# A two-layer trunk on one core: four ordinary tile pairs and 18 Strassen quads per SwiGLU input projection, with weight sums on GpSimd

## What was changed

The ordinary iterations go from three to two per layer (NR), and the quads from 16 to 18 (NQ). The order of evictions, parts, sums and copies on ScalarE and VectorE between the ordinary pairs and the first quad is new. The sums of quads 0 and 1 stay on VectorE; those of the third quad on are made by GpSimd, between its gates. The fourth sum has a semaphore of its own (raws_summed), on which the loads also wait.

```diff
-    NR = 3
+    NR = 2
     NQ = KF - 2 * NR
 # loads of the quads
                         if c % 2 == 0:
                             sp.wait_ge(prod_lo["d"], seen[c // 2])
+                            sp.wait_ge(raws_summed, seen[c // 2])
 # ScalarE, ffn_in
                 split_hi(n + 6)
                 split_hi(n + 7)
-                silu(name, 1, 0)
-                split_hi(n + 8)
-                silu(name, 1, 1)
                 act.wait_ge(comb_ready, C0 + 1)
                 part_hi_of(layer, 0, quarter(hn, 0, 0))
                 part_hi_of(layer, 1, quarter(hn, 0, 1))
-                split_hi(n + 9)
...
                 act.wait_ge(unit_done, seq(L0 - 3))
                 product_hi("a", 0, layer, 0)
                 product_hi("a", 0, layer, 1)
-                silu(name, 2, 1)
+                act.wait_ge(comb_ready, C0 + 2)
+                part_hi_of(layer, 2, sraw_of(0))
+                silu(name, 1, 0)
+                act.wait_ge(comb_ready, C0 + 3)
+                part_hi_of(layer, 3, sraw_of(1))
+                silu(name, 1, 1)
...
 # VectorE, quad_step
                 product_lo("b", q + 1, layer, i)
+                if q == 0:
+                    part_lo_of(layer, 6, sraw_of(2))
                 product_lo("d", q + 1, layer, i)
                 c22(q, layer, i)
-                if not out:
-                    sums_1_3(q + 2, layer, i)
                 c11(q + 1, layer, i)
                 if out:
                     split_lo(base[out], 512)
                 else:
                     product_lo("a", q + 2, layer, i)
-                    sums_2_4(q + 2, layer, i)
                 product_lo("c", q + 1, layer, i)
 # VectorE, ffn_in
                 ffn_evict(name, 1, 1, g0)
-                split_lo(n + 8)
-                combine(3, quarter(hn, 0, 0), ALU.subtract, quarter(hn, 1, 0))
                 part_lo_of(layer, 0, quarter(hn, 0, 0))
+                part_lo_of(layer, 1, quarter(hn, 0, 1))
+                sums_1_3(0, layer)
                 ffn_evict(name, 1, 2, g0)
...
                 sums_2_4(0, layer)
                 product_lo("a", 0, layer)
-                ffn_evict(name, 2, 1, g0)
+                part_lo_of(layer, 2, sraw_of(0))
                 product_lo("b", 0, layer)
-                ffn_evict(name, 2, 2, g0)
+                combine(3, quarter(hn, 0, 0), ALU.subtract, quarter(hn, 1, 0))
+                ffn_evict(name, 1, 3, g0)
+                part_lo_of(layer, 3, sraw_of(1))
+                product_lo("c", 0, layer)
+                product_lo("a", 1, layer)
+                part_lo_of(layer, 4, sraw_of(3))
+                c11(0, layer)
                 sums_1_3(1, layer)
-                product_lo("c", 0, layer)
+                part_lo_of(layer, 5, quarter(hn, 1, 1))
                 sums_2_4(1, layer)
...
                 product_lo("d", 0, layer)
-                part_lo_of(layer, 6, sraw_of(2))
 # GpSimd
+            def next_sums(name, layer, q, i):
+                Q = NQ * layer + q + 2
+                for unit in range(2):
+                    pool.wait_ge(landed[2 * q + unit],
+                                 i * 16 + 16 * landings(base[name] + 4 * NR + 2 * (q + 2) + unit))
+                pool.wait_ge(prod_lo["b"], i * 2 + (Q - 1))
+                pool.wait_ge(prod_lo["c"], i * 2 + (Q - 1))
+                pool.tensor_tensor(sums(q + 2, 0), raw(q, 0, 0), raw(q, 1, 0), ALU.add).then_inc(sum_ready, 1)
+                pool.tensor_tensor(sums(q + 2, 2), raw(q, 1, 0), raw(q, 1, 1), ALU.add).then_inc(sum_ready, 1)
+                pool.wait_ge(sum_ready, i * 6 + (3 * Q + 1))
+                pool.tensor_tensor(sums(q + 2, 1), sums(q + 2, 0), raw(q, 1, 1), ALU.add).then_inc(sum_ready, 1)
+                pool.wait_ge(sum_ready, i * 6 + (3 * Q + 3))
+                pool.tensor_tensor(sums(q + 2, 3), sums(q + 2, 1), raw(q, 0, 1), ALU.add).then_inc(raws_summed, 1)
...
             def ffn_gate(name, layer):
...
+                pool.wait_ge(part_lo, 7 * (layer + 1))
+                with pool.Fori(0, NQ // 2 - 1) as i:
+                    for q in range(2):
+                        next_sums(name, layer, q, i)
+                        quad_gate(layer, i * 2 + (NQ * layer + q + 1), i * 2 + (2 * NR + q))
+                for q in range(NQ - 2, NQ):
+                    quad_gate(layer, NQ * layer + q + 1, 2 * NR + q)
```

More of the change, by code:

```diff
@@ L306, in trunk_kernel @@
         part_hi, part_lo = sem("part_hi_ready"), sem("part_lo_ready")
-        sum_ready = sem("weight_sum_ready")
+        sum_ready, raws_summed = sem("weight_sum_ready"), sem("raw_weights_summed")
         prod_hi = {of: sem(f"product_weights_{of}_hi_ready") for of in "abcd"}
@@ L521, in out_phase @@
                             sp.wait_ge(prod_lo["d"], NQ * (LAYER[name] + 1) - 1 + j // 2)
+                            sp.wait_ge(raws_summed, NQ * (LAYER[name] + 1) - 1 + j // 2)
                         else:
@@ L1326, in product_hi @@
                 else:
-                    act.wait_ge(sum_ready, i * 8 + (4 * Q + (3 if of == "b" else 4)))
+                    if of == "b":
+                        act.wait_ge(sum_ready, i * 6 + (3 * Q + 3))
+                    else:
+                        act.wait_ge(raws_summed, i * 2 + (Q + 1))
                     src = sums(q, (2 if of == "c" else 0) + kh)
@@ L1431, in ffn_in @@
                 product_hi("c", 0, layer, 1)
+                copy_p1(0, layer)
+                product_hi("a", 1, layer, 0)
+                wait_product("P2", 0, layer)
+                product_hi("a", 1, layer, 1)
                 act.wait_ge(unit_done, seq(L0))
@@ L1434, in ffn_in @@
                 part_hi_of(layer, 4, sraw_of(3))
-                copy_p1(0, layer)
+                copy_q5(0, layer)
                 part_hi_of(layer, 5, quarter(hn, 1, 1))
-                product_hi("a", 1, layer, 0)
-                wait_product("P2", 0, layer)
-                product_hi("a", 1, layer, 1)
+                copy_u2(0, layer)
+                product_hi("d", 0, layer, 0)
+                part_hi_of(layer, 6, sraw_of(2))
                 silu_c11(0, layer)
[L1441 to L1444, removed]
                 quad_step(name, 0)
@@ L1900, in sums_2_4 @@
                 Q = NQ * layer + q
-                dve.wait_ge(sum_ready, i * 8 + (4 * Q + 1))
+                dve.wait_ge(sum_ready, i * 6 + (3 * Q + 1))
                 dve.tensor_tensor(sums(q, 1), sums(q, 0), raw(q, 1, 1), ALU.add).then_inc(sum_ready, 1)
-                dve.wait_ge(sum_ready, i * 8 + (4 * Q + 3))
-                dve.tensor_tensor(sums(q, 3), sums(q, 1), raw(q, 0, 1), ALU.add).then_inc(sum_ready, 1)
+                dve.wait_ge(sum_ready, i * 6 + (3 * Q + 3))
+                dve.tensor_tensor(sums(q, 3), sums(q, 1), raw(q, 0, 1), ALU.add).then_inc(raws_summed, 1)
             def tile_of(q, i):
@@ L2233, in _, with quad_gate @@
             u_body(GRP // 2 - 1, last=True)
+            def next_sums(name, layer, q, i):
[11 more added lines that the diff above has]
+                pool.tensor_tensor(sums(q + 2, 3), sums(q + 2, 1), raw(q, 0, 1), ALU.add).then_inc(raws_summed, 1)
+            def quad_gate(layer, count, tile):
+                pool.wait_ge(c21_act, count)
+                pool.wait_ge(c22_out, count)
+                pool.wait_ge(c12_out, count)
+                w = wtile(tile)
+                pool.tensor_tensor(w, w, up, ALU.mult).then_inc(quad_gated, 1)
             def ffn_gate(name, layer):
```

## What the kernel has to compute

```python
def swiglu(h, w_in, w_out):
    g, u = jnp.split(h @ w_in, 2, axis=-1)
    return (jax.nn.silu(g) * u) @ w_out

# trunk, per layer:
    x = x + rms_norm(m, g[1])                      # m: gMLP mixer or RG-LRU mixer
    f = swiglu(rms_norm(x, g[2]), ffn_w_in[li], ffn_w_out[li])
    x = x + rms_norm(f, g[3])
```

## Where the time went without the edit

| | |
|---|---|
| median of 3 runs | 1508.47 us (1508.04 to 1508.66) |
| profiled execution, its own time | 1508.73 us, span 1507.2 us |
| TensorE busy | 1498.5 us (99%), 10922 matmuls |
| VectorE busy | 968.6 us (64%) |
| ScalarE busy | 689.6 us (46%) |
| GpSimd busy | 214.2 us (14%) |
| granted TensorE clock, mean of the span | 1.0 of full speed |
| chain that ended last | TensorE 98%, VectorE 1% |

### One profiled run, no edit

How to read it: one execution, slowest core, us unless ns; L and a number is a source line. 1 busy time by engine, 2 the same in 40 slices (tenths; PEclk the granted TensorE clock), 3 DMA queues, 4 the chain that set the end, 5 groups by cost and what they waited for, 6 DMA issues and landing times.

```text
span 1507.2 us, 27754 instructions
## 1 busy us (share of the span) xinstructions
PE 1498.5 (99%) x10922; PEld 1481.2 (98%) x10922; DVE 968.6 (64%) x1350; ACT 689.6 (46%) x1131; POOL 214.2 (14%) x173
## 2 busy tenths in 40 slices
PE   9999999999999999999999999999999999999998
PEld 8999999999999999999999999999999999999998
DVE  6454577667344588777764438889588877755444
ACT  5244432324343444655553435286563555554433
POOL 0100033333000002121110000505002111210002
PEclk9999999999999999999999999999999999999999
DMA  7322232322222212423332323212222333333211
GB/s 242 106 74 72 76 110 79 96 86 90 82 84 84 84 44 71 112 83 111 84 110 83 95 68 94 85 44 91 87 60 85 84 96 99 83 99 98 82 60 68
DMA packets 171568, 133.55 MB, mean 89 GB/s; under 512 B 4920, under 2 KB 149584, under 8 KB 171348
## 3 DMA queue, kind: packets, MB, share of 16 engines
q1 hardware_dynamic: 169812, 128.30, 28.5%
q0 software_dynamic: 1664, 3.95, 1.0%
HBM read 128.92 MB, written 3.29 MB: 88 GB/s over the span
## 4 chain that ended last, share of the span: by engine, by line
PE 98%; DVE 1%; ACT 0%; DMA 0%; issue 0%; SPq 0%; POOLq 0%; POOL 0%; ACTq 0%
PE ps L568 97%; DVE hl L1875 0%; PE ps L634 0%; DMA wide<-in_x_prompt_dram 0%; ACT hh L1312 0%; DVE wlo L1887 0%; DVE yb L1812 0%; POOLq L81 0%; POOL xT L2293 0%; PE ps L1029 0%; PE ps L718 0%; DVE acc L1554 0%; DVE hl L1577 0%; ACT whi L1054 0%; DVE wide L1915 0%
## 5 line engine op out<-in xcount | busy, mean ns | idle before, releaser
L568 PE MATMUL ps<-hh,whi 128*128 128x288 f32 x2624 | 642.5, 297 | 0.0
L568 PE MATMUL ps<-hh,wlo 128*128 128x288 f32 x2624 | 637.5, 295 | 0.0
L568 PE MATMUL ps<-hl,whi 128*128 128x288 f32 x2624 | 637.5, 295 | 0.0
L568 PEld LDWEIGHTS ps<-hh,whi 128*128 128x128 f32 x2624 | 446.7, 188 | 2.2 <-DVE wlo L1537 0.2
L568 PEld LDWEIGHTS ps<-hh,wlo 128*128 128x128 f32 x2624 | 447.5, 188 | 0.0
L568 PEld LDWEIGHTS ps<-hl,whi 128*128 128x128 f32 x2624 | 447.4, 188 | 0.0
L1054 ACT ACTIVATE whi<-stage 128x1024 fp32r<-128x1024 f32 (+2 forms) x176 | 174.4, 999 | 377.8 <-PE ps L568 377.8
L1537 DVE TENSOR_TENSOR wlo<-stage,whi 128x1024 fp32r<-128x1024 f32 (+2 forms) x176 | 208.6, 1190 | 205.3 <-ACT whi L1054 205.0
L568 PE MATMUL ps<-eh,whi 128*128 128x288 f32 x512 | 151.6, 296 | 0.3 <-DVE wlo L1887 0.3
L568 PE MATMUL ps<-el,whi 128*128 128x288 f32 x512 | 151.1, 295 | 0.0
L568 PE MATMUL ps<-eh,wlo 128*128 128x288 f32 x512 | 150.6, 294 | 0.0
(11 more groups left out here) (201 smaller groups left out, 1562.7 us busy)
## 6 DMA issues: line engine op xcount, KB each, us to landing
stage<-in_ffn_w_in_dram SPq DMA_DIRECT2D x88, 512.0 KB, 4.0
stage<-in_ffn_w_out_dram SPq DMA_DIRECT2D x40, 512.0 KB, 3.9
stage<-in_gm_w_in_dram SPq DMA_DIRECT2D x32, 384.0 KB, 3.5
stage<-in_gm_w_in_dram SPq DMA_DIRECT2D x24, 512.0 KB, 3.8
stage<-in_gm_w_out_dram SPq DMA_DIRECT2D x24, 512.0 KB, 3.8
stage<-in_rg_w_in_dram SPq DMA_DIRECT2D x16, 512.0 KB, 3.8
stage<-in_rg_w_out_dram SPq DMA_DIRECT2D x8, 512.0 KB, 3.9
wide<-in_x_prompt_dram SPq DMA_DIRECT2D x4, 512.0 KB, 7.1
```

The source lines that it names most:

```text
L568: return pe.matmul(out, w, x, start=start, stop=stop, skip_group_check=more)
```

## Timing with the edit

Run time went up by 0.88%.

The changed kernel takes 1521.55 us (median of 6 runs, 1521.22 to 1522.83) against 1508.57 us for the kernel before beside it: 13.0 us slower, ratio 1.0088 with a 95% interval of 1.0075 to 1.0101. The profiled execution's span is 1520.0 us.

The account below looks back on a forecast made before the run. TensorE was taken to bound the kernel. Per layer, 5 to 6 us of new waits against 3.2 us saved lose about 2.3 us, 4.6 in all, giving 1513 us, range 1503 to 1526.

Parts of the forecast that it names:

- the entry into the quads: Before the first quads of each layer: VectorE already late, new TensorE waits there lose about 2.3 us per layer, 4.6 in all.
- the upper end: Steady quads: the long tail up to 1526 us, from GpSimd and VectorE blocking each other in every quad.
- The saving: Two ordinary pairs per layer become quads, 84 matmuls for 96: 48 fewer in all, at most 6.4 us off.
- the sum of the new waits: Entry into the quads: 5 to 6 us of new TensorE waits per layer, against 3.2 us saved.
- the first product 1.6 us late: Start of quad 0: 6.9 us of VectorE work after 569.0 us, so a start near 576 instead of 574.3 us.
- 1.5 us more before quad 1's P1: Before the second quad's P1: VectorE needs 7.9 us for 6.4 us of products.
- two VectorE operations: At the entry: two fall beside GpSimd's gates and are stretched, as a sum that took 1.92 instead of 0.68 us.
- the steady quads: Quads of 11.3 us: GpSimd's four sums and gate take 6.5 to 9.7 us, VectorE loses 2.6 us; no wait expected.
- The counter-scenario: Entry: VectorE stays just ahead of TensorE as early idle gaps close; nearly all 6.4 us stay, 1503 us (faster: 0.22).

## Review

### Why the direction was right and the size too small

The forecast was 1513 us, in a range of 1503 to 1526 us, with a slower kernel as the likeliest outcome; the changed kernel took 1521.6 us. The direction was right, and so was the place of the loss, the entry into the quads. The size was not: 13.0 us were lost where 4.6 us were forecast. That the time lies inside the range is in part luck, since the upper end had been kept for GpSimd and VectorE blocking each other in every quad. They do hold each other up there (GpSimd's third sum takes 2.29 us on average between 650 and 750 us, and 1.28 us beside an idle VectorE), but TensorE does not wait for it.

**The main cause.** Two ordinary pairs less per layer shorten, by 25.6 us, the stretch of TensorE work behind which VectorE prepares the quads, while of VectorE's list for the first two quads only four evictions and four low copies go (0.67 and 1.13 us each, 7 us); the sums that move to GpSimd begin with the third quad. VectorE is busy without a break from 551 to 596 us and TensorE waits for it. With the seven low parts of the tokens cut to a ninth of their columns, 7 to 8 us of VectorE's time per layer, and all else as changed (the products read the high part where a low one is meant, with as many matmuls), the kernel took 1507.5 us instead of 1521.6: the whole loss is gone, and the ratio to the kernel before is 0.9998 (0.9988 to 1.0007).

**The saving was as forecast.** The forecast took 96 matmuls for an ordinary pair and 84 for a quad, 48 fewer in all at 0.134 us, 6.4 us. The count is 10,874 after 10,922, and the pace in the quads is unchanged. In TensorE's busy time half the clock behind two waits hides the saving (1499.0 us for 1498.5); in the kernel that differs only by an earlier load, where the clock stayed at 1.00 at the entry, it is 1492.3 us, 6.2 us less than before. It is only that the waits cost more. Counted from the end of the last ordinary matmul at 574.13 us, with 1.60 us for a product, the first layer's releases are late by:

| product | products ahead | could start, us | started, us | late, us |
|---|---|---|---|---|
| P1 of quad 0 | 0 | 574.13 | 577.07 | 2.94 |
| P1 of quad 1 | 4 | 580.53 | 586.19 | 5.66 |
| P4 of quad 0 | 7 | 585.33 | 593.19 | 7.86 |
| P4 of quad 1 | 14 | 596.53 | 606.15 | 9.62 |

9.6 us late less 3.2 us saved is 6.4 us per layer, 12.8 us for both; 13.0 us were measured.

**The step that was mis-sized** is the sum of the new waits, forecast as 5 to 6 us per layer and measured as 9.6. As far as quad 1's P1 that sum held. The forecast had the first product 1.6 us late and 1.5 us more before quad 1's P1, and counted two VectorE operations that GpSimd's gates (its multiplications of g by u) stretch by about 1.2 us each: 5.6 us, where 5.7 were measured. (The terms ahead of the first product make 7.05 us as they are written, not 6.9; VectorE took 6.95 there without the stretch.) The two gates added 1.1 us to a sum (1.78 us for 0.69) and 1.25 us to a low copy (2.46 for 1.21). The Trainium skill, in "SBUF — State Buffer", section "Who interferes with whom", says that a VectorE instruction with two SBUF inputs contends with a GpSimd instruction that reads SBUF. By that rule the trace agrees: operations with two SBUF inputs are stretched (a low part from 1.35 to 2.45 us where the load came earlier), and one that reads PSUM beside GpSimd's sums keeps its 0.44 us. What the sum lacked lies behind quad 1's P1, on two paths that the forecast left out.

- ScalarE works in order. The copy of P7 that P4 waits for stands behind the high copies of b, and those wait for VectorE's sums. The forecast followed VectorE to its low copies and not the detour over ScalarE: P4 of quad 0 was 7.9 us late, 2.2 us more than quad 1's P1.
- The forecast ended at quad 1's own operands. The load of quad 2's weights waits for one of the last copies of quad 0 in VectorE's list (592.1 us), lands 7 us later, and then come three GpSimd sums (5 us) and ScalarE's copies: P4 of quad 1 was 9.6 us late, 1.8 us more.

These are not prices of their own, since each release hides what came before it. With that copy moved forward in the list, so that the load landed earlier, the time stayed at 1521.7 us: the sums then ran beside VectorE's list and stretched it by 4 us.

Nor is the clock the missing term, though the trace invites that reading. In the first layer of the changed kernel only 6.0 of the 9.6 us are idle time of TensorE (2.94, 1.06 and 1.98 us), and most of the rest is matmuls that ran at half the clock (0.50 granted, 1.2 of 2.4 GHz) for about 3 us behind each of the two longest waits: P1 of quad 0 took 3.0 us instead of 1.6. With these two waits filled with idle matmuls the clock was full throughout and the time was 1521.0 us, since TensorE then waited for the next release instead. What the half clock takes, TensorE would have waited.

**What was expected of the steady quads was right.** The forecast put GpSimd's five operations at 6.5 to 9.7 us of a quad and expected no wait. They took 9.9 us of 11.2, a little above that, and TensorE did not wait; GpSimd's sums alone, on the kernel with three ordinary iterations, gave 1508.7 us against 1508.4. Nor does their move to GpSimd make the loss at the entry: with the sums back on VectorE and everything else changed, the time was 1525.3 us, 3.7 us worse. VectorE then stands still for the load, 3.65 us in the first layer.

**The counter-scenario**, that the idle gaps of VectorE close and the 6.4 us stay, failed because there was too little idle time to close: between 569 and 600 us VectorE had been idle for 4.8 us in the kernel before (1.81, 1.79, 0.49 and 0.75 us). Now it ran without a gap, and TensorE waited all the same. Whether some other order with two ordinary iterations would do better was not tried, nor was the new order with three, so what the order itself costs or saves is not shown; the run with the shortened low parts shows that the list would have to lose about 7 us per layer merely to come out even.

### What to carry to other kernels

Before replacing costly work by cheaper work on the bound engine, ask what hides behind the costly work: here 25.6 us of ordinary matmuls covered a list that another engine needed most of that time for, and 3.2 us saved cost 9.6 us. Add up that list to its last consumer, through in-order queues of third engines and through loads that wait for a buffer, and not only to the first product. And when a wait is removed without any gain in time, look at the next release: a list that is too long shows up wherever it is next consumed.

### What the runs showed of the hardware that was not expected

- A wait of TensorE of 2.94 us was followed by three microseconds at a granted clock of 0.50 in the changed kernel; a wait of 2.93 us at the same place, in the kernel that differs only in releasing quad 2's load earlier, was not, and the clock stayed at 1.00 (each row one microsecond of that kernel: TensorE busy, granted clock, DMA share, GB/s):

```profile
574.00:575.00 1.00, 0.00 (x0) 1.00 0.00 0
575.00:576.00 1.00, 0.00 (x0) 1.00 0.00 0
576.00:577.00 1.00, 0.67 (x5) 1.00 0.00 0
577.00:578.00 1.00, 1.00 (x10) 1.00 0.00 0
```

- What GpSimd's sums add to a VectorE operation does not grow with its length: where they started early, 1.1 us was added to operations with two SBUF inputs that take 0.45, 0.68 and 1.35 us by themselves, and 0.7 us to the next one, of 1.22 us. A GpSimd sum of 512 elements took 1.28 us while VectorE was idle and 2.27 us beside it.
